# Small tables first, x casts moved up, and both parts of odd x tiles on GpSimd

**Profile.** One profiled execution on the slowest core, in us unless ns is written; L12 is line 12 of the kernel. 1 busy time (PEld: TensorE's weight loads), 2 busy tenths in 40 slices (PEclk: granted clock), 3 DMA queues, 4 the chain that ended last, 5 costly groups with the idle time before them and its releaser, 6 DMA issues.

```text
span 451.2 us, 7463 instructions; the slowest of 8 cores (447.3 to 451.2 us)
## 1 busy us (share of the span) xinstructions
PE 408.5 (91%) x2868; PEld 372.7 (83%) x2868; DVE 296.3 (66%) x408; ACT 260.3 (58%) x466; POOL 168.2 (37%) x171
## 2 busy tenths in 40 slices
PE   2980988979999999998999899999999999999994
PEld 2870978868767777775799799999999999999993
DVE  3734666779796797767999765555555555555542
ACT  4732465668287878879966544444444444444443
POOL 1026596536983583557544212112112112112111
PEclk9997899998999999999999899999999999999995
DMA  7985597655600000000345366555565555552002
GB/s 193 307 258 211 183 314 259 173 176 185 187 1 1 0 2 0 0 1 1 92 142 191 137 190 191 188 185 188 187 186 188 186 187 187 185 188 92 1 1 93
DMA packets 20976, 63.62 MB, mean 141 GB/s; under 512 B 3116, under 2 KB 4140, under 8 KB 20044
## 3 DMA queue, kind: packets, MB, share of 16 engines
q1 hardware_dynamic: 20940, 63.14, 44.4%
HBM read 62.06 MB, written 1.05 MB: 140 GB/s over the span
## 4 chain that ended last, share of the span: by engine, by line
PE 59%; DVE 14%; issue 6%; ACT 6%; POOL 6%; DVEq 0%; ACTq 0%; POOLq 0%
PE ps L70 15%; PE ps L72 15%; PE ps L71 14%; PE ps L1207 2%; PE ps L1208 2%; PE ps L1224 2%; PE ps L1225 2%; PE ps L1226 2%; DVE p_lo L1056 2%; PE ps L1175 2%; POOL q_raw L705 2%; DVE mx L1525 1%; ACT probs L1379 1%; DVE v_hi L1570 1%; POOL o_sb L686 1%
## 5 line engine op out<-in xcount | busy, mean ns | idle before, releaser
L1149 POOL TENSOR_TENSOR silu<-silu,rs 128x256 f32<-128x256 f32 x22 | 31.2, 1417 | 151.1 <-ACT silu L1493 151.1
L1379 ACT ACTIVATE probs<-ps 128x512 f32<-128x512 f32 (+1 forms) x68 | 40.8, 600 | 22.3 <-PE ps L1208 21.4
L1056 POOL TENSOR_TENSOR p_lo<-probs,p_hi 128x512 fp32r<-128x512 f32 x28 | 38.4, 1371 | 36.5 <-ACT p_hi L65 36.5
L65 ACT ACTIVATE p_hi<-probs 128x512 fp32r<-128x512 f32 (+1 forms) x68 | 42.4, 630 | 0.0
L65 ACT ACTIVATE rounded<-ws_raw 128x1024 fp32r<-128x1024 f32 x26 | 27.4, 1055 | 25.1 <-PE ps L72 25.1
L1056 DVE TENSOR_TENSOR p_lo<-probs,p_hi 128x512 fp32r<-128x512 f32 x36 | 29.3, 821 | 16.9 <-ACT p_hi L65 16.8
L70 PE MATMUL ps<-wkv_hi,rounded 128*128 128x256 f32 x112 | 33.4, 298 | 6.0 <-DVE x_lo L450 6.0
L65 ACT ACTIVATE k_st<-ws_raw 128x1024 fp32r<-128x1024 f32 x19 | 20.1, 1059 | 23.5 <-PE ps L72 23.5
L1570 DVE TENSOR_TENSOR v_hi<-ws_raw,v_hi 128x1024 fp32r<-128x1024 f32 x18 | 25.0, 1388 | 12.1 <-ACT v_hi L65 12.0
L65 ACT ACTIVATE v_lo<-ws_raw 128x1024 fp32r<-128x1024 f32 x18 | 19.1, 1062 | 23.3 <-PE ps L72 23.3
L71 PE MATMUL ps<-wkv_lo,rounded 128*128 128x256 f32 x112 | 32.4, 289 | 0.0
(11 more groups left out here) (306 smaller groups left out, 1541.6 us busy)
## 6 DMA issues: line engine op xcount, KB each, us to landing
ws_raw<-in_w_stream SPq DMA_DIRECT2D x74, 512.0 KB, 4.4
x_tok<-in_x_tok SPq DMA_DIRECT2D x16, 512.0 KB, 5.8
ws_raw<-in_x_rest SPq DMA_DIRECT2D x7, 1024.0 KB, 9.2
ws_raw<-in_w_qu SPq DMA_DIRECT2D x16, 256.0 KB, 7.9
x_own<-in_x_own SPq DMA_DIRECT2D x4, 288.0 KB, 7.6
q_raw<-in_w_kv SPq DMA_DIRECT2D x2, 512.0 KB, 11.3
out_x<-y_out SPq DMA_DIRECT2D x3, 256.0 KB, 2.9
rope<-in_rope SPq DMA_DIRECT2D x1, 480.0 KB, 21.4
```

The source lines that it names most:

```text
L65: return act.activation(hi, src, ACT.Copy, scale=scale)
L1056: subtract(low_part[r, n % RING, :], probs[r, n % P_RING, :], p_hi[r, n % RING, :].bitcast(F32), ALU.subtract).then_inc(pool_lo_done if on ...
L1149: pool.tensor_tensor(silu[:, f % 2, :], silu[:, f % 2, :], rs2[:], ALU.mult).then_inc(scaled_done, 1)
L1379: act.activation(probs[0:r, n % P_RING, :], ps[0:r, 4 + (g + kt) % 2, :], ACT.Exp, scale=SCALE).then_inc(exp_done, 1)
```

**Old kernel.**

| what | value |
|---|---|
| time, median of 3 runs | 459.41 us (458.36 to 482.37) |
| time of the profiled execution | 453.03 us |
| its span on the slowest core | 451.2 us (all cores 447.3 to 451.2) |
| TensorE busy | 408.5 us, 91% |
| VectorE busy | 296.3 us, 66% |
| ScalarE busy | 260.3 us, 58% |
| GpSimd busy | 168.2 us, 37% |
| DMA | 63.62 MB, mean 141 GB/s |

**Reference program.**

```python
h = rmsnorm(h_res, norm_mix[l])
proj = h @ w_in[l]
q = proj[..., :D_ATTN].reshape(B, L, N_HEADS, HEAD_DIM)
k = proj[..., D_ATTN:D_ATTN + D_KV].reshape(B, L, N_KV_HEADS, HEAD_DIM)
v = proj[..., D_ATTN + D_KV:D_ATTN + 2 * D_KV].reshape(B, L, N_KV_HEADS, HEAD_DIM)
u = proj[..., D_ATTN + 2 * D_KV:]

q = apply_axial_rope(rmsnorm(q, q_norm[l]), cos, sin)
k = apply_axial_rope(rmsnorm(k, k_norm[l]), cos, sin)
attn = rmsnorm(gqa_bidirectional(q, k, v), attn_out_norm[l])
pool = rmsnorm(multiscale_pool(u, w_pool[l]), pool_scale[l])
```

**Change tried.**

- The loads of `q_norm`, `k_norm`, `ident` and the angles of the core's own tiles and of the meta rows are issued ahead of `w_kv` and x. The angles of the other tiles stay where they were.
- GpSimd makes the high and then the low part of each odd x tile (`split_odd` in place of `cast_odd`); VectorE makes the even low parts only. The counter of low parts becomes two.
- In the loop over pairs, the splits of the next pair's x stand ahead of the norms, sums and scaling of the pair before, on all three engines.
- `turn_keys(0)` comes behind the second tile of pair 2 and not between its tiles. `query_out(1)` is made in two halves in two iterations, and `query_add(1)` comes behind the diagonals. On ScalarE the last `rows_of` comes behind two pooling weights, whose wait on the sums of squares is for two fewer; some other steps of VectorE and GpSimd change places.

The diff, without the hunks that only rename a counter:

```diff
+        def wait_pairs(eng, pairs):
+            eng.wait_ge(x_lo_even, pairs)
+            eng.wait_ge(x_lo_odd, pairs)
+
         def wait_cast(eng, t):
...
                 elif c >= X_PAIRS:
-                    sp.wait_ge(x_lo_done, CT * (c - X_PAIRS + 1))
+                    wait_pairs(sp, c - X_PAIRS + 1)
                 sp.dma_start(x_raw[:, slot_of(c)], a["x_rest"][c]).then_inc(x_in[slot_of(c)], 16)
+
+            def load_angles(at, j):
+                sp.dma_start(rope[:, at].rearrange("p n s c -> p n (s c)"), a["rope"][:, at]).then_inc(rope_in[j], 16)
...
                     sp.dma_start(wq_raw[:, w, :], a["w_qu"][w]).then_inc(w_in[w], 16)
+            for i, g in enumerate(("q_norm", "k_norm")):
+                sp.dma_start(g_qk[:, i, 0, :], a[g].unsqueeze(0).broadcast_to([P, HD])).then_inc(const_in, 16)
+            sp.dma_start(ident[:], a["ident"]).then_inc(const_in, 16)
+            load_angles(slice(0, CT), 0)
+            load_angles(slice(NT, NKT), 0)
             for h in range(2):
...
             load_x(0)
-            sp.dma_start(ident[:], a["ident"]).then_inc(const_in, 16)
-            for i, g in enumerate(("q_norm", "k_norm")):
-                sp.dma_start(g_qk[:, i, 0, :], a[g].unsqueeze(0).broadcast_to([P, HD])).then_inc(const_in, 16)
-            sp.dma_start(rope[:, 0:CT].rearrange("p n s c -> p n (s c)"), a["rope"][:, 0:CT]).then_inc(rope_in[0], 16)
             load_rows(0)
...
             load_rows(1)
-            sp.dma_start(rope[:, CT:].rearrange("p n s c -> p n (s c)"), a["rope"][:, CT:]).then_inc(rope_in[1], 16)
+            load_angles(slice(CT, NT), 1)
             for c in range(2, REST):
...
             for w in range(KT):
-                sp.wait_ge(x_lo_done, CT * (4 if w < KT // 2 else 5))
+                wait_pairs(sp, 4 if w < KT // 2 else 5)
                 sp.dma_start(wu_raw[:, w, :], a["w_qu"][KT + w]).then_inc(w_in[w], 16)
...
                 act.wait_ge(u_scaled, (k + 1) // 2) if k % 2 else act.wait_ge(w_in[k], 32)
-                act.wait_ge(ss_done, NKT) if half == 0 else act.wait_ge(kv_done, NKT)
+                act.wait_ge(ss_done, NKT - 2 if k < KT // 2 else NKT) if half == 0 else act.wait_ge(kv_done, NKT)
                 split_hi(act, u_slice(q)[0], src, gain).then_inc(w_hi_done, 1)
...
                 key_squares(i - 1)
+                if i + 1 < PAIRS:
+                    split_even(i + 1)
                 rows_of(i - 1)
...
                 head_norm(i - 1)
-                if i + 1 < PAIRS:
-                    split_even(i + 1)
                 values_high(i - 1)
-            rows_of(LAST)
             pool_weight_high(0)
             pool_weight_high(1)
+            rows_of(LAST)
             key_squares(LAST)
...
                 hi, lo = hi_lo(t)
-                dve.tensor_tensor(lo, raw_tile(t), hi.bitcast(F32), ALU.subtract).then_inc(x_lo_done, 1)
+                dve.tensor_tensor(lo, raw_tile(t), hi.bitcast(F32), ALU.subtract).then_inc(x_lo_even, 1)
...
             split(2, 0)
-            split(2, 1)
             norms(0)
...
             key_terms(1)
+            query_sums(1)
             split(3, 0)
             values_low(0)
-            split(3, 1)
             norms(1)
...
             values_low(1)
-            query_sums(1)
             query_norms(1)
...
                     chunk_maximum(1)
+                if i + 1 < PAIRS:
+                    split(i + 1, 0)
                 norms(i - 1)
...
                 key_norms(i - 1)
-                if i + 1 < PAIRS:
-                    split(i + 1, 0)
                 if i == TAIL_AT + 1:
                     tail_maximum()
-                if i + 1 < PAIRS:
-                    split(i + 1, 1)
-                values_low(i - 1)
                 if i == LAST - 1:
                     chunk_maximum(0)
+                values_low(i - 1)
             chunk_maximum(2)
+            pool_weight_low(0)
             norms(LAST)
-            pool_weight_low(0)
             key_terms(LAST)
             key_sums(LAST)
+            chunk_maximum(3)
             pool_weight_low(2)
-            chunk_maximum(3)
             key_norms(LAST)
...
                 n, r, t0 = len(tiles(i)), rows(i), tiles(i)[0]
-                if i < 2:
-                    pool.wait_ge(rope_in[i], 16)
-                else:
+                if i >= 2:
+                    pool.wait_ge(rope_in[1], 16)
                     pool.wait_ge(k_terms, i - 1)
...
-            def cast_odd(i):
+            def split_odd(i):
                 t, c = tiles(i)[1], i - FIRST
...
                     pool.wait_ge(kv_done, TILES.index(t - X_RING) + 1)
-                pool.tensor_copy(hi_lo(t)[0], raw_tile(t)).then_inc(x_hi_odd, 1)
+                hi, lo = hi_lo(t)
+                pool.tensor_copy(hi, raw_tile(t)).then_inc(x_hi_odd, 1)
+                pool.wait_ge(x_hi_odd, i - FIRST + 1)
+                pool.tensor_tensor(lo, raw_tile(t), hi.bitcast(F32), ALU.subtract).then_inc(x_lo_odd, 1)
...
-            def query_out(j):
+            def query_out(j, only=None):
                 pool.wait_ge(q_added, j + 1)
...
                     pool.wait_ge(wkv_lo_done, KT)
-                for g in range(KV):
+                for g in range(KV) if only is None else (only,):
                     for dup in range(2):
...
                                                   rsq[:, j, g * HG:(g + 1) * HG].unsqueeze(2).broadcast_to([P, HG, HD]), ALU.mult)
-                last.then_inc(q_post, 1)
+                if only != 0:
+                    last.then_inc(q_post, 1)
...
             pool.wait_ge(q_angles_done, 1)
-            pool.wait_ge(rope_in[0], 16)
+            pool.wait_ge(rope_in[0], 32)
             angles_of(q_angles[:], rope[:, 0:CT], g_qk[:, 0].rearrange("p s n -> p (s n)"), CT, P, q_angles_done)
             key_angles(0)
+            key_angles(1)
             query_add(0)
-            key_angles(1)
             key_add(0)
-            cast_odd(2)
+            split_odd(2)
             query_eps()
...
             key_scale(0)
-            cast_odd(3)
+            split_odd(3)
             key_add(1)
...
             for i in range(3, PAIRS):
+                if i + 1 < PAIRS:
+                    split_odd(i + 1)
                 key_add(i - 1)
...
                 eps_squares(i - 1)
-                if i + 1 < PAIRS:
-                    cast_odd(i + 1)
                 key_scale(i - 1)
-                if i == NORMS_AT - 1:
-                    query_add(1)
-                if i == NORMS_AT:
-                    query_out(1)
                 if i == NORMS_AT - 1:
...
                         pool.tensor_scalar(rs_diag[0:r, columns(t)], ident[0:r, 0:r], rs[0:r, n:n + 1], None, ALU.mult).then_inc(diag_done, 1)
+                    query_add(1)
+                if i in (NORMS_AT, NORMS_AT + 1):
+                    query_out(1, i - NORMS_AT)
+            pool_weight_low(1)
             eps_squares(LAST)
-            pool_weight_low(1)
             key_add(LAST)
...
                 if not own(t):
-                    pe.wait_ge(x_lo_done, t - CT + 1)
+                    pe.wait_ge(x_lo_odd if j else x_lo_even, i - FIRST + 1)
                 if i >= 3 and j == 0:
...
                         chunk(2 * (i - LAST + 1) + j)
-                    if i >= 2 and j == 0:
+                    if i >= 2 and j == (i == 2):
                         turn_keys(i - 2)
...
```

More of the change, by code:

```diff
@@ L135, in project @@
         w_hi_done, w_lo_done, w_used = sem("p_w_hi_done"), sem("p_w_lo_done"), sem("p_w_used")
-        x_hi_even, x_hi_odd, x_lo_done = sem("p_x_hi_even"), sem("p_x_hi_odd"), sem("p_x_lo_done")
+        x_hi_even, x_hi_odd, x_lo_even, x_lo_odd = sem("p_x_hi_even"), sem("p_x_hi_odd"), sem("p_x_lo_even"), sem("p_x_lo_odd")
         ss_done, sd_done, rs_done, eps_done = sem("p_ss_done"), sem("p_sd_done"), sem("p_rs_done"), sem("p_eps_done")
@@ L283, in raw_free @@
             if w in (0, 1):
-                sp.wait_ge(x_lo_done, CT * REST)
+                wait_pairs(sp, REST)
             elif w in (6, 7):
-                sp.wait_ge(x_lo_done, CT * (REST - 1))
+                wait_pairs(sp, REST - 1)
             else:
```

**After the run.** The kernel now needs 0.61% more time.

The changed kernel took 457.68 us (median of 20 runs, 456.69 to 466.29), beside 457.33 us for the kernel before (20 runs, 452.42 to 482.37). The ratio is 1.0061, with a 95% interval of 1.0032 to 1.009: slightly slower, about 2.8 us, where 6 to 7 us less had been forecast. (In some executions one die of the chip shows a lower granted clock and a longer time; ratios leave these out, and the two experiments that issue w_kv ahead of the tables have one execution each without it, their traces being of others.)

What follows compares the result with a forecast made beforehand. TensorE works for 91% of the span, but in the first stage the other engines feed it, with GpSimd late. 8 - 1 - 2 + 1 gave about 6 to 7 us gained: 452.5 us, range 447.5 to 458.

Steps and rivals of the forecast that it cites:

- GpSimd sets the pace and gives back some 2 us: Loop over pairs, first stage: GpSimd gains 2.6 us per pair, reaching 8 to 10 us in three iterations; loss some 2 us.
- The tables ahead of w_kv cost up to 1 us: Start of the first stage: issuing the small tables before w_kv takes up to 1 us off the gain.
- About 40 us in place of 45.6: End of GpSimd's first key scaling: counted from its first sum at about 30 us, without the idle 6.64 us.
- It should stand about 8 us ahead: TensorE at the turn of the first keys: about 8 us ahead, with the pair's second tile (about 3 us) done before.
- The clock: TensorE's clock, 0.76 between 40 and 60 us, should fall less after a shorter wait, for about 1 us gained.
- 8 - 1 - 2 + 1: First stage, in us: TensorE's lead, less tables, less GpSimd's pace, plus clock; about 6 to 7 us gained, later stages unchanged.
- The strongest way to the other side: GpSimd's low parts slow to 4.5 us each for seven tiles, TensorE waits, time near 462 us; slower by over 2%: 0.04.

**Why the prediction was wrong.**

The forecast was 452.5 us, 6 to 7 us gained, inside a range of 447.5 to 458. The time of 457.68 us lies inside the range, but the move went the other way: 0.61% slower than before. That it lies inside is luck: the forecast started from 459.41 us, the median of three runs, while 457.68 over the ratio of 1.0061 puts the kernel before near 455 us.

**The main cause.** The low part of the odd x tile was given to GpSimd and, in the same change, put ahead of the key sum in the loop over pairs. Key sum, squares, norm and scaling form a ring: GpSimd makes the squares, VectorE and ScalarE the norm, and GpSimd waits 1.60 us for it before it can scale the keys. Before, the cast stood in that wait and left 0.6 us of it, and GpSimd had another 3.5 us of idle time per turn in the later pairs. Now the wait is empty, the cast and the low part, 3.5 us, stand ahead of the ring, and up to pair 6 GpSimd has no other gap, so its turn sets the pace. The stretch from the first key scaling to the last grew from 58.9 to 65.3 us. With the split put back behind the squares on GpSimd alone, and every instruction still on the same engine, the stretch was 56.4 us and the kernel took 448.24 us, 1.05% less than before the change (interval 0.6 to 1.5%). That one placement turned a gain of about 5 us into a loss of about 3. Turn by turn (us from one key scaling to the next, slowest core of each; the columns are the steps of keys, 1 the meta rows, 2 to 8 the pairs):

| kernel | 1 | 2 | 3 | 4 | 5 | 6 | 7 | 8 |
|---|---|---|---|---|---|---|---|---|
| before | 5.95 | 5.98 | 8.35 | 8.02 | 7.41 | 7.45 | 8.36 | 7.06 |
| after | 6.73 | 8.56 | 10.78 | 9.33 | 9.35 | 8.09 | 5.41 | 7.01 |
| after, with GpSimd's split behind the squares | 6.73 | 6.85 | 9.33 | 7.73 | 7.74 | 6.56 | 4.72 | 6.87 |

In steps 2 to 6 the last two rows differ by 1.45 to 1.71 us, about the one wait of 1.60.

**"GpSimd sets the pace and gives back some 2 us."** The engine was right and the size was wrong. This is the step that failed most: the term was 6.4 us. A turn had been put at 6.3 us of work, "with short waits near 7", and a loss was counted in three iterations only, those with query work or the diagonals of the row norms (steps 3 to 5 of the table). Three things were missing. First, the wait ahead of each scaling: 0.6 us was taken from the old order, where the cast hid most of the norm's delay; with the cast moved away it was 1.60 us. The trace of the kernel before already showed this, in the turn of pair 7, which has no cast in it:

```profile
96.48 0.62 POOL L686 TENSOR_TENSOR o_sb<-o_sb,rsh 128x256 f32<-128x256 f32 x1 [1.60 <-DVE rsh L488]
```

Second, GpSimd's meetings with VectorE: two of the low parts took 3.25 us in place of 2.40, and two query products 2.17 us in place of 1.18. Third, the turn of pair 2 has no query work, was not among the three, and took 8.56 us in place of 5.98. In the other direction the work was put too high: the rows give 5.7 us with the measured low part (5.9 with the 2.6 us assumed for it), so that a plain turn with the whole wait, 7.3 us, lies near the 7 of the forecast by luck. A wait that is short because something else stands in it is not short once that something moves.

**"The tables ahead of w_kv cost up to 1 us."** The term was 3.5 us: with w_kv issued first again, attention started 3.5 us earlier. No working stood behind the 1 us. The queue issues loads one behind the other: the five small ones, 224 KB in all, took 3.4 us to issue, about 0.7 us each. By the medians of the cores, w_kv was issued 3.5 us later than before and reached ScalarE 3.5 us later. The Trainium skill's page "DMA: Bandwidth & Descriptors", section "Issuing engines are not separate DMA queues", calls the sequencer's time to start a DMA usually small relative to the DMA itself. For one load the trace agrees (0.74 us to issue `ident`, 10.2 us to landing); it is the sum of five of them, ahead of a load that everything waits for, that counted here.

**"About 40 us in place of 45.6" for the first scaling.** The 45.6 is the slowest core; by the medians it was 44.3 before, 39.5 with w_kv issued first, and 43.2 in the change as made, and the last difference is the tables' term. So without the tables 4.7 of the 5.6 us came. In the slowest core of the run with w_kv first the key sum began at 30.6 us, as forecast, and the scaling ended at 41.3: the chain was about 1 us too short, 9.8 us by the forecast and 10.8 as measured, as the cast and the low part took 4.5 us together and not 3.6, beside VectorE's subtraction.

**"It should stand about 8 us ahead."** This was the 5.6 us and about 3 us of TensorE's work, the second tile of pair 2 done ahead of the turn of the first keys. The 3 us were counted as a gain at the end of the stage, but behind the turn GpSimd, not TensorE, set the pace, so nothing of them shows there: TensorE stood in six waits for key scalings, 12.1 us in all. No run put this turn of keys back alone, so this is read from the waits.

**The clock** fell less, as forecast (0.91 in place of 0.76 between 40 and 60 us, in the slowest cores), but no gain from it can be seen: TensorE waited for GpSimd in that stretch. Behind the new wait for w_kv it was low instead, 0.57 to 0.66 from 24 to 28 us in four of eight cores, where it had been 1.00.

**The sum**, at the start of attention and by medians: 4.7 us gained at the first scaling, 3.7 lost there by the tables (3.5 where attention starts), 6.4 lost in the stretch, 1.0 gained behind it, which is 4.4 us lost, where 8 - 1 - 2 + 1 had been forecast.

**The strongest way to the other side** was that GpSimd's low parts would be slowed by VectorE to 4.5 us each and TensorE would wait for odd tiles. That did not happen: five of seven took 2.4 us, two 3.25, and TensorE waited only 0.3 us for an odd tile. The right engine was named, but the wait came from the keys, not from x.

The moves pay when taken apart. The small tables moved first and nothing else, on the kernel before, gave 449.29 us (ratio 0.99): the wait of 6.6 us for the large rope table was worth more than the later w_kv costs. With w_kv ahead of the tables and the odd low parts on VectorE the one execution that can be compared took 447.01 us, the shortest of all. The new order on ScalarE and VectorE shortened the stretch by 2.2 us (56.4 in place of 58.6, with GpSimd's split behind the squares in both). Moving the low part to GpSimd is not needed for that: with it back on VectorE and the rest as changed, the kernel took 449.9 us, beside 448.24 with it on GpSimd in the better place; these intervals overlap, so which engine is better is open.

Attention started 4.4 us later, but the span grew by about 3.4 us only (medians of the dies). Where the later stages won this 1 us stays open.

**What to carry to other kernels.**

Before moving work forward on an engine that runs in program order, look for the wait that it fills at present, and for the chain that leaves this engine and comes back to it: where that engine has no other gap, work put ahead of such a chain is paid in full in every turn, and the same work put inside the chain's wait is free up to the length of the wait (1.60 us per turn here). Price small loads by their issue time on the queue as the trace shows it (about 0.7 us each here), not by their bytes alone, and keep a load on which the first matmuls depend ahead of them, unless they end a longer wait elsewhere. Once another engine paces a loop, do not add time saved on TensorE to the sum.

**What the runs showed of the hardware that was not expected.**

GpSimd's subtraction of one 128x1024 tile from another took 2.40 us, the same one on VectorE 1.20 us at its shortest. The Trainium skill's page "GPSIMD Engine Reference", section "4.1 Engine selection", puts GpSimd about two times slower for operations of two inputs; the trace agrees, 2.40 / 1.20 = 2.0.

Each of the two engines makes the other's operation longer when they meet, and by the rest of the one that was first. In the kernel after:

```profile
89.28 1.04 POOL L678 CAST rounded<-ws_raw 128x1024 fp32r<-128x1024 f32 x1
90.40 3.26 POOL L680 TENSOR_TENSOR x_lo<-ws_raw,rounded 128x1024 fp32r<-128x1024 f32 x1
```

```profile
89.65 1.75 DVE L458 TENSOR_TENSOR x_lo<-ws_raw,rounded 128x1024 fp32r<-128x1024 f32 x1
```

VectorE's subtraction starts at 89.65 inside GpSimd's cast, which ends at 90.32, and 90.32 + 1.20 = 91.5, near its end at 91.40. GpSimd's subtraction starts at 90.40, and 91.40 + 2.40 = 93.8, near its end at 93.66. The Trainium skill's page "SBUF — State Buffer", section "🎯 Summary: rules for kernel authors", says that when VectorE has two SBUF inputs while GpSimd reads SBUF, the second to start is blocked until the first is done; these rows agree with that to 0.2 us. With the order put back on GpSimd alone, the same shows on the key scaling, which started at 81.16 us and took 1.60 us, where it takes 0.61 alone, while this subtraction of VectorE ran until 82.29:

```profile
80.28 2.01 DVE L458 TENSOR_TENSOR x_lo<-ws_raw,rounded 128x1024 fp32r<-128x1024 f32 x1
```

So in that kernel four of the scalings (1.60 to 1.62 us each) still pay about 1 us for such a meeting, ahead of TensorE's turn of the keys. In the kernel after it is the query products that meet VectorE's subtraction and take 2.17 us in place of 1.18. Whether another place for VectorE's subtraction avoids it was not tried.
